# Eight weight-panel splits moved from VectorE to GpSimd, and evictions from ScalarE to VectorE, around a chunked linear attention

## What was changed

GpSimd makes the low parts of eight panels (those whose slots the memory's values free) with a subtraction of its own; VectorE made them before. VectorE takes over from ScalarE the four evictions of the attention's values (`evac_tokens`) and the four of the memory's values (`xv_slot`). The scaling of `x` by the final norm of the first block (`normed_x`) is done in two halves, one after the key decay and one after the levels. The order of ScalarE's high parts follows.

```diff
--- before.py
+++ after.py
@@ -1063,6 +1063,11 @@
     pool.wait_ge(s.panel_done, P_VG + 4)
     G.memset(b.ke[:], 0.0).then_inc(s.ke_cleared, 1)
 
+    for p in range(P_XV + RING, P_WOUT2 + RING):
+        pool.wait_ge(s.hi_ready, p + 1)
+        pool.wait_ge(s.lo_ready, p)
+        G.tensor_tensor(b.wl[:, p % RING, :], b.stage[:, p % RING, :], f32(b.wh[:, p % RING, :]),
+                        ALU.subtract).then_inc(s.lo_ready, 1)
     pool.wait_ge(s.gmean_ready, 1)
     G.tensor_tensor(b.grs, b.gmean, b.expo, ALU.pow).then_inc(s.gpow_done, 1)
     for n in (4, 5, 6):
@@ -1446,35 +1451,19 @@
     act.wait_ge(s.kd_shift, 1)
     A(b.diag[:], b.diag[:], ACT.Exp, scale=1.0 / 16).then_inc(s.kd_exped, 1)
     hi(Panel(P_VG + 2 + RING))
-    act.wait_ge(s.rs_ready, 1)
-    for t in range(TT):
-        if t < TT - 1:
-            act.wait_ge(s.v_done, 6 + t + 1)
-        else:
-            act.wait_ge(s.panel_done, P_VG + 4)
-        A(b.vg[:, t, :], b.ps[:, (E_VG + t) % 4, :], ACT.Copy, scale=b.rs[:, t:t + 1]).then_inc(s.evac, 1)
+    hi(Panel(P_VG + 3 + RING))
     A(b.qb[:].rearrange("p r t -> p (r t)"), run, ACT.Exp, scale=1.0 / 16).then_inc(s.b_exped, 1)
-    hi(Panel(P_VG + 3 + RING))
     act.wait_ge(s.kd_turned, 1)
     A(b.kdt[:], b.ps[:, 4:6, :].rearrange("p r (t k) -> p r t k", t=TT), ACT.Copy).then_inc(s.kd_copied, 1)
-    def memory_values(m):
-
-        hi(Panel(P_XV + m + RING))
-        if m % 4 == 3:
-            act.wait_ge(s.mpow_done, 1)
-            for t in range(MT):
-                A(b.vx[:, t, 512 * (m // 4):512 * (m // 4) + 512], b.ps[:, (E_XV + 2 * (m // 4) + t) % 4, :],
-                  ACT.Copy, scale=b.mrs[:, t:t + 1]).then_inc(s.evac, 1)
-
     for n, size in enumerate(LEVELS):
         act.wait_ge(s.shifted, n + 1)
         _, first, second = level_views(b.ee[:, n % 2, :], size)
         A(second, second, ACT.Exp, scale=1.0 / 16).then_inc(s.level_exped, 1)
         A(first, first, ACT.Exp, scale=-1.0 / 16).then_inc(s.level_exped, 1)
-        if n:
-            memory_values(n - 1)
+        if n != 1:
+            hi(Panel(P_XV + max(n - 1, 0) + RING))
     for m in (6, 7):
-        memory_values(m)
+        hi(Panel(P_XV + m + RING))
 
 
     act.wait_ge(s.level_ready, len(LEVELS))
@@ -1766,6 +1755,7 @@
         V.tensor_tensor(kd.rearrange("p (c t) -> p c t", t=CHUNK),
                         chunks[:, :, CHUNK - 1:CHUNK].to_broadcast([P, 2 * NC, CHUNK]), chunks,
                         ALU.subtract).then_inc(s.kd_shift, 1)
+        normed_x((0, 1, 2, 3))
 
     def decayed_keys():
         dve.wait_ge(s.kd_exped, 1)
@@ -1781,11 +1771,8 @@
             st.mark(V.scalar_tensor_tensor(b.x[:, c, :], b.x[:, c, :], col(b, "final_norm_g", c), b.rowa[:],
                                            ALU.mult, ALU.mult))
 
-    normed_x(range(KT))
-    for u, step in enumerate((running_sums, key_decay, decayed_keys)):
-        dve.wait_ge(s.panel_done, P_VG + u + 1)
-        lo(Panel(P_VG + u + RING))
-        step()
+    evac_tokens(P_VG, E_VG, 6, b.vg, (running_sums, key_decay, decayed_keys))
+    lo(Panel(P_VG + 3 + RING))
     dve.wait_ge(s.late_in, 32)
     dve.wait_ge(s.a_cleared, 2)
 
@@ -1797,6 +1784,13 @@
     dve.wait_ge(s.b_exped, 1)
     dve.wait_ge(s.q_scaled, 1)
     V.tensor_tensor(qb, qb, q, ALU.mult).then_inc(s.qb_ready, 1)
+
+    def xv_slot(m):
+        dve.wait_ge(s.panel_done, P_XV + m + 1)
+        if m % 4 == 3:
+            for t in range(MT):
+                V.tensor_scalar(b.vx[:, t, 512 * (m // 4):512 * (m // 4) + 512], bank(E_XV + 2 * (m // 4) + t),
+                                b.mrs[:, t:t + 1], None, ALU.mult).then_inc(s.evac, 1)
 
     def shift(n):
 
@@ -1842,6 +1836,7 @@
                               src).then_inc(s.level_taken, 1)
 
     shift(0)
+    xv_slot(0)
     shift(1)
     dve.wait_ge(s.ke_cleared, 1)
     apply(0)
@@ -1865,15 +1860,14 @@
             shift(n + 2)
         if n:
             take(n)
-        lo(Panel(P_XV + n - 1 + RING))
+        xv_slot(1 + n)
     take(len(LEVELS))
 
 
     for k in range(4):
         dve.wait_ge(s.y_hi, k + 1)
         V.tensor_tensor(b.yl2[:, k, :], b.oa[:, k, :], f32(b.yh2[:, k, :]), ALU.subtract).then_inc(s.y_ready, 1)
-    for m in (6, 7):
-        lo(Panel(P_XV + m + RING))
+    normed_x((4, 5, 6, 7))
     for n, h in enumerate(HEAD_ORDER):
         dve.wait_ge(s.og_squared, n + 1)
         V.tensor_tensor(b.og[:, h, :], b.ps[:, 4 + h, :], b.rg[:, h, :], ALU.mult).then_inc(s.og_evac, 1)
@@ -1888,6 +1882,7 @@
         V.scalar_tensor_tensor(b.yl2[:, 4 + h, :], b.og[:, h, :], b.half_gn, f32(b.yh2[:, 4 + h, :]),
                                ALU.mult, ALU.subtract).then_inc(s.y_ready, 1)
 
+    dve.wait_ge(s.lo_ready, P_WOUT2 + RING)
     residual_loop(P_WOUT2, E_WOUT2, "norm_xattn", 3)
 
     def key_rest(h):
```

## What the kernel has to compute

```python
def second_block(x, mem, ...):
    h = rms_norm(x, norm_mix[l])
    proj = h @ w_in[l]
    qa, ka, va, qg, kg, vg, glr, rg = jnp.split(proj, offsets, axis=-1)
    o_a = moba_attention(...)
    log_a = jax.nn.log_sigmoid((glr @ w_gate_up[l] + b_gate[l])) / G_GATE_NORM
    o_g = gla_chunked(qg, kg, vg, log_a)          # S_t = diag(a_t) S_{t-1} + k_t^T v_t, o_t = q_t S_t
    o_g = rms_norm(o_g, g_norm[l]).reshape(B, T, G_WIDTH) * jax.nn.silu(rg)
    x = x + jnp.concatenate([o_a, o_g], axis=-1) @ w_out[l]
    h = rms_norm(x, norm_xattn[l])
    m = rms_norm(mem, norm_mem[l])
    qx = (h @ w_xq[l]).reshape(B, T, X_HEADS, X_HEAD_DIM)
    kx, vx = jnp.split(m @ w_xkv[l], 2, axis=-1)
    ...
```

## Baseline

| | |
|---|---|
| median of 3 runs | 1541.97 us (1541.82 to 1544.52) |
| the profiled execution | 1544.52 us, span 1542.8 us |
| TensorE busy | 1505.1 us, 98% |
| VectorE busy | 877.2 us, 57% |
| ScalarE busy | 562.4 us, 36% |
| GpSimd busy | 24.6 us, 2% |
| mean granted TensorE clock | 0.993 |

### One profiled run, no edit

One profiled execution on the slowest core, in us unless ns is written; L12 is line 12 of the kernel. 1 busy time (PEld: TensorE's weight loads), 2 busy tenths in 40 slices (PEclk: granted clock), 3 DMA queues, 4 the chain that ended last, 5 costly groups with the idle time before them and its releaser, 6 DMA issues.

```text
span 1542.8 us, 20518 instructions
## 1 busy us (share of the span) xinstructions
PE 1505.1 (98%) x7096; PEld 1229.2 (80%) x7096; DVE 877.2 (57%) x1396; ACT 562.4 (36%) x827; POOL 24.6 (2%) x20
## 2 busy tenths in 40 slices
PE   7999999999999999999999999899999999999996
PEld 6877778788888888888887877788878888888885
DVE  6736664675755565343457777955664652255432
ACT  5214543333433333333335544434443321123220
POOL 0000000000000000000000000000000000000000
PEclk9999999999999999999999999999999999999998
DMA  6623222222322222232332231322122322222211
GB/s 239 207 83 96 75 83 88 82 82 96 109 95 95 96 98 100 101 103 100 110 112 80 99 110 62 99 69 82 56 74 82 107 100 90 93 96 97 95 66 55
DMA packets 43014, 148.95 MB, mean 97 GB/s; under 512 B 4632, under 2 KB 5032, under 8 KB 42836
## 3 DMA queue, kind: packets, MB, share of 16 engines
q1 hardware_dynamic: 38688, 137.38, 26.6%
q10 hardware_dynamic: 4276, 10.89, 2.1%
HBM read 146.13 MB, written 6.06 MB: 99 GB/s over the span
## 4 chain that ended last, share of the span: by engine, by line
PE 70%; issue 24%; DVE 4%; ACT 1%; DMA 0%; DVEq 0%; POOLq 0%; POOL 0%; ACTq 0%
PE ps L1078 22%; PE ps L1080 22%; PE ps L1079 22%; PE ps L1208 1%; PE ps L1221 1%; DVE wl L691 1%; DVE a L1841 1%; DVE qe L1828 0%; PE ps L1118 0%; PE ps L2180 0%; DVE x L2027 0%; PE ps L1111 0%; DMA x<-x_dram 0%; DVE s L1669 0%; DVE msum L1641 0%
## 5 line engine op out<-in xcount | busy, mean ns | idle before, releaser
L478 ACT ACTIVATE wh<-stage 128x1024 fp32r<-128x1024 f32 x255 | 270.0, 1059 | 565.5 <-PE ps L1080 564.7
L1078 PE MATMUL ps<-hh,wh 128*128 128x512 f32 x1096 | 436.0, 398 | 10.4 <-DVE hl L703 10.3
L1080 PE MATMUL ps<-hh,wl 128*128 128x512 f32 x1096 | 428.2, 391 | 0.0
L1079 PE MATMUL ps<-hl,wh 128*128 128x512 f32 x1096 | 427.6, 390 | 0.0
L691 DVE TENSOR_TENSOR wl<-stage,wh 128x1024 fp32r<-128x1024 f32 x255 | 311.8, 1223 | 195.1 <-ACT wh L478 195.0
L1078 PEld LDWEIGHTS ps<-hh,wh 128*128 128x128 f32 x1096 | 206.3, 188 | 59.4 <-issue 14.4
L1080 PEld LDWEIGHTS ps<-hh,wl 128*128 128x128 f32 x1096 | 206.1, 188 | 44.2
L1079 PEld LDWEIGHTS ps<-hl,wh 128*128 128x128 f32 x1096 | 206.5, 188 | 39.8
L1080 PE MATMUL ps<-ah,wl 128*128 128x512 f32 x432 | 170.6, 395 | 0.0
L1078 PE MATMUL ps<-ah,wh 128*128 128x512 f32 x432 | 170.6, 395 | 0.0
L1079 PE MATMUL ps<-al,wh 128*128 128x512 f32 x432 | 170.6, 395 | 0.0
(11 more groups left out here) (307 smaller groups left out, 1819.2 us busy)
## 6 DMA issues: line engine op xcount, KB each, us to landing
stage<-stream_dram SPq DMA_DIRECT2D x255, 512.0 KB, 3.3
bias_lines<-bias_line ACTq DMA_DIRECT2D x1, 3840.0 KB
x<-x_dram ACTq DMA_DIRECT2D x4, 512.0 KB, 9.4
bias<-bias_lines ACTq DMA_DIRECT2D x4, 512.0 KB, 4.9
out_dram<-x SPq DMA_DIRECT2D x8, 256.0 KB, 2.2
bias<-bias_lines ACTq DMA_DIRECT2D x4, 256.0 KB, 2.9
mem<-mem_dram ACTq DMA_DIRECT2D x1, 1024.0 KB, 4.7
early<-early_dram SPq DMA_DIRECT2D x1, 512.0 KB, 11.6
```

Source lines behind the costliest of these rows:

```text
L478: A(b.wh[:, p.slot, :], b.stage[:, p.slot, :], ACT.Copy).then_inc(s.hi_ready, 1)
L1078: MM(out, wh, xh, start=start, stop=False, skip_group_check=True)
L1079: MM(out, wh, xl, start=False, stop=False, skip_group_check=True)
L1080: return MM(out, wl, xh, start=False, stop=stop, skip_group_check=True)
```

## A guess before measuring

VectorE was taken to bound the seven levels, TensorE just behind. Gains of 5.0 us less 1.3 and 0.6 left 3.1 us; 4 us of GpSimd conflict made about 1 us slower: 1543 us, 8 in 10 between 1538.5 and 1549.5.

## On the chip

Slower: a run takes 0.7% more time than it did.

The changed kernel takes 1554.78 us (median of 4 runs, 1549.8 to 1555.77) where the kernel before took 1541.89: a ratio of 1.007, 95% interval 1.0052 to 1.0089. Timed beside it once more, it took 1554.0 us against 1544.7, a ratio of 1.0052 (1.0036 to 1.0067). It is slower, by less than 1%. The profiled execution took 1551.23 us, with a span of 1549.5 us.

A forecast was written before the change was run, and what follows sets the result against it.

The forecast's parts named there:

- a draw: Whole kernel: 1543 us called likeliest; chances 0.22 faster, 0.43 same, 0.35 slower.
- the term for this conflict: Beside VectorE's shifts and products in the levels: eight GpSimd instructions reading two tiles cost VectorE 0.5 us each, 4 us.
- the strongest way to the slower side: Each GpSimd subtraction holds VectorE for most of its 2 us, eight times: 12 us net of the gain, about 1551 us.
- Where the limit lay: Seven-level loop of the linear attention: VectorE never idles at 5.66 us per level; TensorE waits 0.83 us of that.
- The gain without the conflict: Whole kernel: 5.0 us saved in the levels, less 1.3 and 0.6 us for copies VectorE takes over: 3.1 us faster.
- The six intervals between the levels: Seven-level loop: without the split VectorE needs 4.53 us per level, saving up to 0.83 us each, 5.0 us over six.
- TensorE's own work: Level matmuls: TensorE starts them every 5.66 us and waits 0.83 us of that, so its work is 4.83 us.
- The later start: Ahead of the levels: four value copies on VectorE delay the diagonal copy about 2 us, about 1.3 us on the path.
- The evictions on VectorE: Four value copies put about 1.3 us on the path; four memory-value copies, 2.8 us, leave about 0.6 us outside TensorE's slack.

## Looking back

### Why the prediction was wrong

The prediction was a draw, 1543 us, at most 1549.5; 1554.78 us was measured. It had VectorE as the limit of the seven levels, a gain of 3.1 us in all from the splits that leave it, and 4 us of that lost again where GpSimd reads beside it.

**The main cause.** While GpSimd subtracts, a VectorE instruction with two tiles in SBUF that comes second stands still until the subtraction ends. In the changed kernel six rows of VectorE are stretched by 11.2 us in all (a keys' product of 2.75 us, where it is 0.69 by itself), against 7.9 us of splits that left the levels. With GpSimd writing zeros to the same tiles by memsets, reading nothing, and all else as changed, the rows are back at 0.69 us and the kernel takes 1537.97 us. That is 6.9 us less than the kernel before on that chip (ratio 0.9962), and 14 to 17 us less than the change by its two ratios (1.0052 and 1.007).

**The step that failed** is the term for this conflict: 0.5 us for each of eight subtractions, 4 us. Six of the eight held such an instruction up, by 2 us in five cases and by 1 us in one, 11.2 us. The price is the rest of GpSimd's instruction, not a share of it; half a microsecond fits neither the subtraction's length (at least 2 us was estimated, 2.37 us measured) nor any row. The case was there as the strongest way to the slower side, "most of its 2 us, eight times", and was given too small a chance. Its sum does not close: "12 us net of the gain" on top of 1542 us is 1554, which is what came, and not the 1551 us written there. The Trainium skill ("SBUF — State Buffer", section "Who interferes with whom") says that a VectorE instruction with two SBUF inputs contends with a GpSimd instruction that reads SBUF, and not with one that only writes it. The traces agree on both: 2.75 us beside a subtraction, 0.69 us beside memsets.

**Where the limit lay** was told rightly: VectorE in the levels, TensorE just behind it. **The gain without the conflict** was under-sized, 3.1 us against 6.9 by the medians, and its parts were off both ways. With the memsets the stage from the product sums to the column sums takes 53.28 us instead of 58.96, 5.7 us less:

- The six intervals between the levels give 4.1 us, not the 5.0 us of the prediction. Only three of the six had taken 5.66 us before; the others took 4.64, 5.26 and 4.68. TensorE's own work is 4.56 us in an interval without a wait, not 4.83.
- Behind the levels 2.8 us are saved that the prediction did not count. TensorE waits 1.1 us less there, and its next 16 matmuls take 2.05 us instead of 3.68, as its clock does not fall.
- Ahead of the levels 1.2 us are lost.

**The later start** came out as forecast, in part by luck. The prediction had the diagonal copy (the masked copy ahead of the levels) start about 2 us later, behind the value copies that VectorE took over, with 1.3 us of it on the path. It starts 1.9 us later, and from the product sums to the first level's matmuls it is 11.75 us before and 12.95 us with the memsets, 1.2 us more. But the value copies make only 0.8 us of the 1.9; the other 1.1 us is one panel's split, which the change moved from the first level to a place ahead of the diagonal copy, and which the prediction does not name.

**The evictions on VectorE** are the small part. With the subtractions put back on VectorE and the evictions kept there, the kernel took 1546.26 us against 1544.88 (ratio 1.0017). The subtractions alone on GpSimd, with the evictions left on ScalarE, made it 1548.41 us (ratio 1.003). The two do not add up to the whole change, 1.4 and 3.5 us against 9.3 (1554.0 beside 1544.7). In the traces the stage grew by 2.6 us with the subtractions put back and by 5.0 us with the subtractions alone, and by 6.4 and 9.2 us in two executions of the change, which differ by where the clock fell. Why the change costs more by the medians than the two alone is not shown.

**The clock**, which the prediction left out, adds to it. In the changed kernel TensorE waits 3.8 us for the states ahead of the first level, 2 us of it for a held keys' product. The 16 matmuls behind that wait take 3.56 us, where they took 2.02 us before, behind a wait of 1.67 us. The first row is of the kernel before, the second of the changed one:
```profile
959.49 2.02 PE L2162 MATMUL ps<-qe,ke 128*128 128x128 f32 x16 [1.67 <-DVE states L1858]
```
```profile
963.05 3.56 PE L2157 MATMUL ps<-qe,ke 128*128 128x128 f32 x16 [3.81 <-DVE states L1853]
```
The granted clock there is at the lower of its two levels, 1.2 GHz: in a second execution of the change, matmuls of 512 columns start every 0.43 us just behind these and every 0.23 us once it is back at 2.4 GHz. It came back later in that execution, whose span was 1552.3 us and not 1549.5 us: the window from 960 to 970 us has a mean of 0.66 there and 0.83 in the first. That makes 1.2 us of the 2.8 us between the two. The other 1.6 us come from a fall behind the last masked copies, which only the longer execution has: 16 matmuls take 3.33 us there, and 2.05 in the other. Where the clock falls differs from one execution to the next.

### What to carry to other kernels

GpSimd's idle time is not free for work that reads SBUF while a busy VectorE reads two SBUF tiles: count up to the whole length of the GpSimd instruction for each meeting, and put such work beside VectorE instructions that read PSUM. An elementwise move from VectorE to GpSimd must save more on VectorE than GpSimd's longer instruction takes from it; here 1.13 us left and 2 us came back. If the work has to be there, shorter GpSimd instructions hold VectorE for less: with each subtraction cut into four pieces the kernel took 1545.66 us, a draw with the kernel before (ratio 1.001), where whole subtractions made it slower (1.0052 and 1.007).

### What the runs showed of the hardware

- The hold works both ways, as two executions show. In the first a subtraction that started at 966.25 us, 0.13 us after one of VectorE's shifts, took 3.36 us, and 2.37 us where it met none: the 0.99 us more are about what was left of the shift (it ended at 967.35). In the second the same subtraction took 3.35 us.
- A GpSimd subtraction of 128x1024 float32 takes 2.37 us undisturbed; VectorE takes 1.22 us for the same. Cut into four, the pieces take 1.0 us each on average beside a busy VectorE.
- A masked copy of VectorE with its data in PSUM and its mask in SBUF is not held: a pair that lay wholly beside a subtraction took 1.30 us, and its like 1.29 us with none beside it.
